# Neighbourhood attention by query block: both heads' scores on two row halves, both heads' value products into two column halves

**Trace summary.** How to read it: one execution, slowest core, us unless ns; L and a number is a source line. 1 busy time by engine, 2 the same in 40 slices (tenths; PEclk the granted TensorE clock), 3 DMA queues, 4 the chain that set the end, 5 groups by cost and what they waited for, 6 DMA issues and landing times.

```text
span 2457.5 us, 32539 instructions
## 1 busy us (share of the span) xinstructions
PE 2365.7 (96%) x11792; PEld 1947.2 (79%) x11792; DVE 962.2 (39%) x1487; ACT 976.9 (40%) x1318; POOL 1121.7 (46%) x686
## 2 busy tenths in 40 slices
PE   7999999999999998999999999999999889999998
PEld 5877888878888886788888887888888667888886
DVE  6454453343433203543543234444365594111101
ACT  4343343343555414333434224455521524444321
POOL 5677333444444453233332553444455564444442
PEclk9999999999999998999999999999999899999999
DMA  5212222223232322122222322233233112222331
GB/s 184 75 51 75 83 68 94 95 65 111 90 102 92 105 95 92 61 75 75 75 76 70 103 96 79 89 96 102 94 112 103 52 35 77 94 95 93 103 98 56
DMA packets 60990, 214.12 MB, mean 87 GB/s; under 512 B 7168, under 2 KB 7424, under 8 KB 60928
## 3 DMA queue, kind: packets, MB, share of 16 engines
q1 hardware_dynamic: 56896, 203.45, 25.3%
q10 hardware_dynamic: 4032, 9.81, 1.2%
HBM read 211.13 MB, written 2.10 MB: 87 GB/s over the span
## 4 chain that ended last, share of the span: by engine, by line
PE 87%; DVE 6%; ACT 3%; issue 2%; DMA 1%; POOL 1%; SPq 0%; DVEq 0%; ACTq 0%; POOLq 0%
PE psum L730 83%; PE psum L839 2%; DVE states L1932 1%; DVE s_t L1586 1%; PE psum L826 1%; ACT z L1314 1%; ACT s_t L1194 1%; ACT xh L1313 1%; DMA masks<-in_masks 0%; DMA stage<-in_w 0%; DVE z L1729 0%; PE psum L926 0%; PE psum L941 0%; PE psum L1042 0%; POOL rstd L609 0%
## 5 line engine op out<-in xcount | busy, mean ns | idle before, releaser
L400 POOL TENSOR_TENSOR w_lo<-stage,w_hi 128x1024 fp32r<-128x1024 f32 x380 | 925.8, 2444 | 1269.5 <-ACT w_hi L1164 1258.1
L730 PE MATMUL psum<-xh,w_hi 128*128 128x512 f32 x1888 | 747.2, 396 | 30.5 <-DVE xl L2056 13.3
L730 PE MATMUL psum<-xl,w_hi 128*128 128x512 f32 x1888 | 741.4, 393 | 0.0
L730 PE MATMUL psum<-xh,w_lo 128*128 128x512 f32 x1888 | 740.9, 392 | 0.0
L1164 ACT ACTIVATE w_hi<-stage 128x1024 fp32r<-128x1024 f32 x377 | 396.6, 1053 | 353.5 <-PE psum L730 352.7
L730 PEld LDWEIGHTS psum<-xh,w_hi 128*128 128x128 f32 x1888 | 358.6, 190 | 113.0 <-issue 20.6
L730 PEld LDWEIGHTS psum<-xh,w_lo 128*128 128x128 f32 x1888 | 358.4, 190 | 76.0
L730 PEld LDWEIGHTS psum<-xl,w_hi 128*128 128x128 f32 x1888 | 359.2, 190 | 72.9
L730 PE MATMUL psum<-g_hi,w_hi 128*128 128x512 f32 x528 | 205.4, 389 | 0.0
L730 PE MATMUL psum<-g_lo,w_hi 128*128 128x512 f32 x528 | 205.4, 389 | 0.0
L730 PE MATMUL psum<-g_hi,w_lo 128*128 128x512 f32 x528 | 205.4, 389 | 0.0
(11 more groups left out here) (354 smaller groups left out, 3260.3 us busy)
## 6 DMA issues: line engine op xcount, KB each, us to landing
stage<-in_w SPq DMA_DIRECT2D x380, 512.0 KB, 3.5
bias<-in_bias ACTq DMA_DIRECT2D x8, 384.0 KB, 3.1
z<-in_x SPq DMA_DIRECT2D x4, 512.0 KB, 8.5
out_x<-out_t SPq DMA_DIRECT2D x4, 512.0 KB, 2.7
masks<-in_masks ACTq DMA_DIRECT2D x2, 576.0 KB, 5.8
rope<-in_rope ACTq DMA_DIRECT2D x2, 512.0 KB, 3.8
p_raw<-in_p ACTq DMA_DIRECT2D x2, 512.0 KB, 3.6
delta<-in_delta ACTq DMA_DIRECT2D x2, 448.0 KB, 4.5
```

The source lines that it names most:

```text
L400: pool.tensor_tensor(w_lo[s][:, :, :], stage[s][:, :, :], w_hi[s][:, :, :].bitcast(F32), ALU.subtract).then_inc(lo_done, 1)
L730: mm = pe.matmul(dst, lhs[i], rhs[j], start=start and n == 0, stop=stop and n == 2)
```

**Old kernel.**

| what | before |
|---|---|
| time, median of 3 (lowest, highest) | 2462.2 us (2457.1, 2464.4) |
| the profiled execution: its own time, its span | 2459.35 us, 2457.5 us |
| TensorE matmuls (PE) busy | 2365.7 us, 96% |
| TensorE weight loads (PEld) busy | 1947.2 us, 79% |
| VectorE (DVE) busy | 962.2 us, 39% |
| ScalarE (ACT) busy | 976.9 us, 40% |
| GpSimd (POOL) busy | 1121.7 us, 46% |
| mean granted TensorE clock | 0.98 |
| share of TensorE in the chain that ended last | 87% |

**Task.**

```python
def neighbourhood_attention(q, k, v, rpb):   # windows of 8 rows x 16 columns
    ...
    def row_step(args):
        ...
        s = jnp.einsum('bhcd,bhrckd->bhcrk', q_row, k_win).astype(jnp.float32) * scale
        row_off = rs + jnp.arange(wr) - r + (NA_WIN_ROWS - 1)
        bias = jnp.take(rpb[:, row_off], col_off, axis=2)
        s = s + bias.transpose(0, 2, 1, 3)[None].astype(jnp.float32)
        pr = jax.nn.softmax(s.reshape(B, H, GRID_W, wr * NA_WIN_COLS), axis=-1)
        pr = pr.reshape(B, H, GRID_W, wr, NA_WIN_COLS).astype(v.dtype)
        return jnp.einsum('bhcrk,bhrckd->bhcd', pr, v_win)
...
for i in range(DEPTH):                       # DEPTH = 2
    proj = x @ w_in[i]
    q_na, k_na, v_na, q_r, k_r, v_r, g_r, gate_a, gate_b = jnp.split(proj, IN_SPLITS, axis=-1)
    ya = neighbourhood_attention(...)
    yb = bidirectional_retention(...)
```

**Patch.** The scores of a step no longer go head by head (all four query blocks of one head, then of the other) but query block by query block. For a block, the three passes alternate between head 0, on rows 0 to 63 of the array and into one bank, and head 1, on rows 64 to 127 and into the other bank; both banks are taken ahead of the first matmul. The value products of a block alternate in the same way between head 0, into partitions 0 to 63 of the result, and head 1, into partitions 64 to 127. Tile i is now block i // 2 of head i % 2, and the other engines follow that numbering. The groups of four tiles hold blocks 0 and 1, then 2 and 3, of both heads.

```diff
-                def scores(hh, js):
+                def scores(j):
                     for r in range(2):
                         pe.wait_ge(*after_result(L, r, ri))
-                    r0 = hh * NA_DH
-                    q, k = ([v[r0:r0 + NA_DH, :] for v in parts] for parts in ((na_q, na_lo[0]), (na_k, na_lo[1])))
-                    for j in js:
-                        dst = take_score(4 * hh + j)
-                        bs = kblocks(j)
-                        keys = slice((j - 1 + bs[0]) * P, (j + bs[-1]) * P)
-                        passes(dst[:, bs[0] * P:(bs[-1] + 1) * P], [v[:, j * P:(j + 1) * P] for v in q], [v[:, keys] for v in k],
-                               True, True).then_inc(score_done, 1)
+                    bs = kblocks(j)
+                    cols = slice(bs[0] * P, (bs[-1] + 1) * P)
+                    keys = slice((j - 1 + bs[0]) * P, (j + bs[-1]) * P)
+                    dst = [take_score(2 * j + hh) for hh in range(2)]
+                    for n, (a_, b_) in enumerate(((0, 0), (0, 1), (1, 0))):
+                        q, k = (na_q, na_lo[0])[a_], (na_k, na_lo[1])[b_]
+                        for hh in range(2):
+                            r0 = hh * NA_DH
+                            mm = pe.matmul(dst[hh][:, cols], q[r0:r0 + NA_DH, j * P:(j + 1) * P], k[r0:r0 + NA_DH, keys],
+                                           start=n == 0, stop=n == 2)
+                            if n == 2:
+                                mm.then_inc(score_done, 1)
...
                 def turn_probs(i):
-                    j = i % CB
+                    j = i // 2
...
-                def pv(i):
-                    hh, j = i // CB, i % CB
-                    if i == 0:
+                def pv(j):
+                    if j == 0:
                         pe.wait_ge(o_norm, it * 4 + 4)
                         pe.wait_ge(v_ready, it + 1)
-                    pe.wait_ge(pt_ready, it * 8 + (i + 1))
-                    r0 = hh * NA_DH
-                    dst = Y_BANK[r0:r0 + NA_DH, j * P:(j + 1) * P]
+                    pe.wait_ge(pt_ready, it * 8 + (2 * j + 2))
                     bs = kblocks(j)
                     for b in bs:
-                        mm = pe.matmul(dst, na_v[:, j - 1 + b, r0:r0 + NA_DH], pt[:, i % 2, b * P:(b + 1) * P],
-                                       start=b == bs[0], stop=b == bs[-1])
-                    mm.then_inc(pv_done, 1)
+                        for hh in range(2):
+                            r0 = hh * NA_DH
+                            mm = pe.matmul(Y_BANK[r0:r0 + NA_DH, j * P:(j + 1) * P], na_v[:, j - 1 + b, r0:r0 + NA_DH],
+                                           pt[:, hh, b * P:(b + 1) * P], start=b == bs[0], stop=b == bs[-1])
+                            if b == bs[-1]:
+                                mm.then_inc(pv_done, 1)
...
-                scores(0, (0, 1))
+                scores(0)
                 turn_v()
-                scores(0, (2, 3))
+                scores(1)
                 feature_unit(L, 3, 3, x_parts, ui, ri)
-                scores(1, (0, 1))
+                scores(2)
                 turn_probs(0)
                 turn_probs(1)
-                scores(1, (2, 3))
+                scores(3)
                 feature_unit(L, 4, 4, x_parts, ui, ri)
                 pv(0)
-                pv(1)
...
-                def mask_scores(hh):
+                def mask_scores(g):
...
-                    add_bias(0)
-                    for j in range(1, CB):
-                        add_bias(j)
-                        mask_row_max(j - 1)
-                    mask_row_max(CB - 1)
+                    add_bias(4 * g)
+                    for i in range(4 * g + 1, 4 * g + 4):
+                        add_bias(i)
+                        mask_row_max(i - 1)
+                    mask_row_max(4 * g + 3)
```

More of the change, by code:

```diff
@@ L858, in attention @@
                 token_units(L, 5, 5, 0, ui, ri)
-                pv(2)
-                pv(3)
+                pv(1)
                 turn_probs(4)
@@ L863, in attention @@
                 token_units(L, 5, 5, 1, ui, ri)
-                pv(4)
-                pv(5)
+                pv(2)
                 turn_probs(6)
@@ L873, in attention @@
                 feature_unit(L, 7, 7, x_parts, ui, ri)
-                pv(6)
-                pv(7)
+                pv(3)
                 feature_unit(L, 8, 8, x_parts, ui, ri)
@@ L1186, in ret_score_hi, with exps @@
                     act.activation(pr_hi[:, m, :], pr[m % 2][:, :], ACT.Copy).then_inc(pr_hi_s, 1)
[L1188 to L1192, removed]
+                def exps(g):
+                    act.wait_ge(nmax_ready, it * 2 + (g + 1))
+                    for i in range(4 * g, 4 * g + 4):
+                        bs = kblocks(i // 2)
                         s = s_t[:, i, bs[0] * P:(bs[-1] + 1) * P]
@@ L1197, in probs_t @@
                 def probs_t(i):
-                    bs = kblocks(i % CB)
+                    bs = kblocks(i // 2)
                     act.wait_ge(pt_done, it * 8 + (i + 1))
@@ L1550, in attention, with add_bias, mask_row_max @@
                 dve.tensor_tensor(d_tab[:, :], d_tab[:, :], d_tmp[:, :], ALU.subtract).then_inc(dterm, 1)
-                def mask_scores(hh):
+                def mask_scores(g):
                     dve.wait_ge(bias_in, it * 16 + 16)
-                    def add_bias(j):
-                        i, bs = 4 * hh + j, kblocks(j)
+                    def add_bias(i):
+                        bs = kblocks(i // 2)
                         cols = slice(bs[0] * P, (bs[-1] + 1) * P)
                         dve.wait_ge(score_done, it * 12 + (i + 1))
-                        dve.tensor_tensor(s_t[:, i, cols], S_BANK[i % 2][:, cols], bias[:, hh, cols], ALU.add)\
+                        dve.tensor_tensor(s_t[:, i, cols], S_BANK[i % 2][:, cols], bias[:, i % 2, cols], ALU.add)\
                             .then_inc(s_free[i % 2], 1)
-                    def mask_row_max(j):
-                        i, bs = 4 * hh + j, kblocks(j)
+                    def mask_row_max(i):
+                        bs = kblocks(i // 2)
                         cols = slice(bs[0] * P, (bs[-1] + 1) * P)
@@ L1565, in mask_row_max, with normalise @@
                         stand(dve, dve_passed)
-                        dve.tensor_tensor_reduce(s_t[:, i, cols], s_t[:, i, cols], masks[:, mask_of(j), cols], 1.0, -3.0e38,
+                        dve.tensor_tensor_reduce(s_t[:, i, cols], s_t[:, i, cols], masks[:, mask_of(i // 2), cols], 1.0, -3.0e38,
                                                  ALU.add, ALU.max, row_max[:, i:i + 1]).then_inc(masked, 1)
-                    add_bias(0)
-                    for j in range(1, CB):
-                        add_bias(j)
-                        mask_row_max(j - 1)
-                    mask_row_max(CB - 1)
-                    dve.wait_ge(masked, it * 8 + (4 * hh + 4))
-                    dve.tensor_scalar(row_nmax[:, 4 * hh:4 * hh + 4], row_max[:, 4 * hh:4 * hh + 4], -1.0, None, ALU.mult)\
-                        .then_inc(nmax_ready, 1)
[L1578 to L1584, removed]
+                    add_bias(4 * g)
[3 more added lines that the diff above has]
+                    mask_row_max(4 * g + 3)
+                    dve.wait_ge(masked, it * 8 + (4 * g + 4))
+                    dve.tensor_scalar(row_nmax[:, 4 * g:4 * g + 4], row_max[:, 4 * g:4 * g + 4], -1.0, None, ALU.mult)\
+                        .then_inc(nmax_ready, 1)
+                def normalise(g):
+                    dve.wait_ge(exp_done, it * 8 + (4 * g + 4))
+                    dve.reciprocal(row_inv[:, 4 * g:4 * g + 4], row_sum[:, 4 * g:4 * g + 4]).then_inc(inv_ready, 1)
+                    dve.wait_ge(inv_ready, it * 2 + (g + 1))
+                    for i in range(4 * g, 4 * g + 4):
+                        bs = kblocks(i // 2)
                         s = s_t[:, i, bs[0] * P:(bs[-1] + 1) * P]
```

**Estimate beforehand.** TensorE, busy 96% of the span, was taken as the bound; 10 us (scores) + 20 (value products) - 2 (rotation wait) - 3 (fills, weight loads) = 25 us, from 2462 to 2437 us, 8 times in 10 within 2427 to 2458 us.

**Outcome.** About level: a run takes 0.4% less time than it did.

| what | before | after |
|---|---|---|
| time, median of 9 | 2460.9 us | 2453.7 us |
| lowest, highest | 2457.1, 2464.4 us | 2448.0, 2456.8 us |
| after / before | | 0.996 (95%: 0.9948 to 0.9971) |
| the profiled execution: its own time, its span | 2459.35, 2457.5 us | 2448.59, 2446.7 us |

The kernel became faster by 0.4%, 7 us by the medians and 10 us by the ratio. Forecast were 25 us.

What follows compares the result with a forecast made beforehand.

Steps and rivals of the forecast that it cites:

- Overlap of the halves: Attention steps: matmuls in different array halves run simultaneously, saving 1.7 us a step on scores before waits, 2.5 on value products.
- fills and weight loads: Paired matmuls: 3 us taken off the gain for fills and for weight loads that do not overlap fully.
- rival that column halves stay serial: Value products: column halves do not overlap since both stream through all 128 rows; only scores gain, about 2453 us.
- The price of the two banks: Scores: each second pair waits for two bias additions, partly behind transposes, leaving a net gain of 1.3 us a step.
- That nothing else waits longer there: Value products: they halve, 2.5 us a step or 20 us, and nothing else there waits longer.
- the one long wait for the rotation: One step waits 4.6 us for VectorE's rotation; what is gained ahead of it is given back, 2 us.

**Why the prediction was wrong.**

The forecast of 25 us held that two matmuls in different halves of the array run at the same time, that this saves 30 us, and that waits and fills give 5 us back. The kernel became faster by 7 to 10 us (ratio 0.996, 0.9948 to 0.9971).

**Main cause.** The saving on TensorE is real, but between the scores and the token projection VectorE sets the pace of the attention step. It normalises four tiles, adds the bias to the two tiles whose banks the fourth block of scores needs, masks, rotates, normalises four more and rotates again; TensorE, now faster, comes earlier to two points that depend on that sequence. In a step of the second layer the wait ahead of the fourth block grew from 0.99 to 2.60 us, and over the whole execution from 6.3 to 19.6 us. In such a step TensorE's own stretches shrank by 3.4 us, and waits with the restarts behind them took 2.0 us of that back (90.11 to 88.68 us). With VectorE's work put in another order (bias of the next tiles between the normalisations, both rotations ahead of the second ones) the kernel with pairing took 2425.2 us and the one without 2442.7 us: by their ratios to the kernel before, 0.9839 and 0.9923, the pairing is then worth about 21 us. Both of these kernels have less time at 1.2 GHz than their fellows in the old order (10 and 7 us within the eight steps, against 31 and 27 us) and a VectorE that is busy for 18 to 21 us less, so not all that the reordering gives is a matter of order; but the 21 us stand between two kernels that share both, at a mean granted clock of 0.983. Moving only the bias additions shifted the wait to the rotation, 4.4 to 27.5 us, and the kernel was as slow as before the change (1.0003).

**Overlap of the halves: right.** The forecast called it an assumption, and the trace after bears it out. Score pairs of 384 columns start 0.17 us apart, as single ones did. A step's score stretches (the first with the transposition of v) shrank by 1.3 us in all; they were forecast to shrink by 1.7 us before waits. Value products shrank from 4.96 to 2.79 us a step, 2.2 us where 2.5 were forecast; the start of each run of matmuls does not halve. Over eight steps that is 5 to 6 us, where 3 us were taken off for fills and weight loads. Where a transposition was put between the two heads, one head's four instructions took 0.58 us, as both heads' eight had together. By the Trainium skill, TensorEngine Tiling (Array Packing), Key Properties, different tiles can load weights and multiply in parallel; these rows agree, in row halves with the three-pass products and in column halves with plain fp32. The rival that column halves stay serial fell with that.

It need not have been an assumption. The forecast said that no row of the trace before shows tiles at work in parallel, and that is a misreading: it has no pair of halves, but in the work for the third block it has quarters. This loop goes through four column quarters of the array in turn:

```profile
1903.03 1.08 PE L1003 MATMUL psum<-c_pow,b_st 128*32 128x128 f32 x32
```

These 32 instructions, each of 128 rows, 32 columns of the array and 128 streamed columns, took 1.08 us; ten value products of 128 streamed columns in one half took 1.24 us. So column tiles that all stream through 128 rows did overlap in the kernel before.

**The price of the two banks: this step failed.** A pair takes both score banks at once. The forecast took 0.4 us a step off for the wait that this brings, from the length of two bias additions partly hidden behind the transposes, and booked a net gain of 1.3 us a step for the scores. Measured, the wait took 1.6 us a step more, so that the scores lost 0.3 us instead. The forecast should have asked when VectorE gets to them. Counted from the start of the transposition of v, TensorE reached the fourth block at 9.16 us before and at 8.46 us after; VectorE began the addition at 9.69 and 9.91 us; TensorE started at 10.15 and 11.06 us. So the wait grew by 1.6 us: 0.7 because TensorE comes earlier, 0.7 for the second and the longer addition, 0.2 because VectorE comes later. The 0.99 us wait of before already said that VectorE came last there, and that whatever TensorE saves ahead of it is lost.

**That nothing else waits longer there: wrong too.** The first half of the token projection takes 6.35 us instead of 5.92 us in a step of the second layer, with a wait of 0.2 us for the rotation that was not there. The chain of waits after runs through VectorE right up to it, so there was no room behind the first wait either. Ahead of the transposition of v TensorE now waits 0.2 us for ScalarE's copy of its input in each of the eight steps, where it did not wait before.

**The first layer.** The forecast took 2 us off for the one long wait for the rotation (4.6 us before). More was lost: the first two steps of the kernel took 95.12 and 95.78 us before and 95.09 and 95.60 us after, the third 94.88 and 92.37 us. In the first, the wait ahead of the fourth block went from 0.67 to 3.67 us. In the second, the wait was 1.98 us, where it was 0.29 us, and the clock fell after it. Busy times and clock in the stretch behind it, after and then before (us; busy us and instructions of PE, PEld, DVE, ACT and POOL; the granted clock; DMA share and GB/s):

```profile
141.00:148.50 7.50, 7.50 (x30) 5.74 (x28) 7.10 (x13) 3.30 (x10) 7.33 (x5) 0.77 0.15 46
```

```profile
139.90:145.50 5.60, 5.60 (x26) 4.43 (x24) 5.45 (x12) 2.88 (x9) 5.43 (x5) 1.00 0.00 0
```

Matmuls of 512 columns started 0.43 us apart there, at 1.2 GHz, for 3 us, and 0.23 us apart afterwards, at 2.4 GHz; the projection took 7.3 us instead of 5.7 us. In this execution a wait of 2.6 us at this place was followed by such a fall in one of five steps (the last of the first layer), and before one of 0.99 us in two of the four steps of the second layer. What decides it was not tested. Within the eight steps the profiled executions have 27 us at 1.2 GHz before and 31 us after, which costs the change an estimated 2 us. The clock also adds to the spread: the three executions with a granted clock of 0.978 or more took 2448.0 to 2448.6 us, and the other six (0.974 to 0.977) 2452.1 to 2456.8 us. So up to about 5 us of the shortfall in the median may go with the clock; most of it does not.

**What to carry to other kernels.**

A matmul that fills half of the array cost next to nothing here beside one that fills the other half: six and six value-product instructions, alternated, took 0.81 us, and six alone 0.80 us. Look in the trace of before for tiles that already overlap. Before a gain on the busiest engine is booked, look for the points where it already waits for another engine, however briefly: what it saves ahead of such a point is lost, and taking one such wait away may only move it to the next point of the other engine's sequence. Follow that engine's whole sequence between two meeting points and reorder it together with the change; here the two together gave 1.6%, the change alone 0.4% and the reordering alone 0.8%.

**What the runs showed of the hardware that I had not expected.**

- The two halves overlap without alternate issue. Four value-product instructions of head 0 followed by four of head 1 took 0.59 us, as when alternated; six and six took 1.08 us, against 0.81 us alternated and 0.80 us for six alone. Behind four instructions the other half started at once, behind six it did not. Score passes issued head after head started in pairs in the same way in the third block (0.73 us, as when alternated), and the kernel's time was the same (ratio 0.9950 against 0.996).
- A normalisation of 384 columns on VectorE takes 0.41 us at its shortest (0.415 us in the median of the kernel before) and took 2.51 us, from 1091.03 to 1093.54 us, where GpSimd subtracted from 1090.95 to 1093.33 us. It is the longest single piece of the sequence that TensorE waits for. It is so in the kernel before as well, where four normalisations took 3.38 us, and in the run with only the bias additions moved, four of them took 5.52 us beside two such subtractions. Of the 64 normalisations 14 took more than 1 us in the changed kernel and 13 in the kernel before, but only 7 and 6 with VectorE's work reordered. By the Trainium skill, GPSIMD Engine Reference, Specifications, GpSimd shares its SBUF interfaces with VectorE and contends with some of VectorE's instructions; the trace agrees. No run took this collision away by itself, so what it costs the kernel is open.
